# A hybrid decoder layer on eight cores: other queue orders on all engines, the scan in place, and 25 products of constants

### What is the reference?

```
hm = rms_norm(x, g_mix) * (1 + sc_m) + sh_m          # six vectors: silu(c) @ w_ada + b_ada
xr, yg, u, v = split(hm @ w_in)
xc  = causal_conv(xr, conv_state, conv_w)            # width 4
r, i = sigmoid(block_diag(xc, w_ra)), sigmoid(block_diag(xc, w_ri))
log_a = LRU_C * r * log_sigmoid(lru_l);  a = exp(log_a)
h   = scan(a, sqrt(-expm1(2 * log_a)) * i * xc)      # h[t] = a[t] h[t-1] + b[t]
rg_out = h * gelu(yg)
sg_out = u * (tril(w_s) @ layer_norm(v) + b_s)       # chunks of 128 tokens
merged = concat(rms_norm(rg_out, g_rg), rms_norm(sg_out, g_sg))
x = x + gt_m * (merged @ w_out)
hf = rms_norm(x, g_ffn) * (1 + sc_f) + sh_f
x = x + gt_f * (square(relu(hf @ w_ff1)) @ w_ff2)
y = rms_norm(x, g_final)                             # SEQ 1024, D_MODEL 1024, D_FF 4096, all f32
```

### Which lines change?

The queues of TensorE, ScalarE and VectorE are put into another order, and some slots and banks change with them. The scan writes over its own input `xc` in place of `rr`; its first half becomes a step of its own, `term`. ScalarE's `gate_values` is cut into `gate_r` and `gate_i`, and `decays` leaves `square_a` and the table load to the caller. VectorE takes the additions of squares, the reciprocals and the decay's series in other places. The recurrent half is normed, merged and multiplied with the output weights ahead of the other half. TensorE gets 25 products of the constant tile `mean_x` with itself (128 columns each) into bank 5 between its first strips. The slots and banks that change:

```diff
-          (("sc_f", 1), 0), (("sh_f", 0), 1), (("sh_f", 1), 3), (("yg", 0), 0), (("u", 0), 1), (("out", 0), 3),
-          (("out", 1), 2), (("ff", 0), 4), (("ff", 1), 0), (("ff", 2), 1), (("ff", 3), 5), (("ff", 4), 6),
+          (("sc_f", 1), 0), (("sh_f", 0), 1), (("sh_f", 1), 3), (("yg", 0), 0), (("u", 0), 2), (("out", 0), 1),
+          (("out", 1), 3), (("ff", 0), 4), (("ff", 1), 0), (("ff", 2), 2), (("ff", 3), 5), (("ff", 4), 6),
...
-          ("v0", (6,)), ("v1", (7,)), ("gr3", (3, 4, 5)), ("sh_f", (6,)), ("gi3", (3, 4, 5)), ("vt", (2,)),
-          ("vts", (7,)), ("yg0", (0,)), ("yg1", (1,)), ("u0", (0,)), ("u1", (1,)), ("mixs", (6,)), ("mix", (2,)),
-          ("ss_sg", (7,)), ("out", (3, 4, 5)), ("ss_rg", (6,)), ("ss_o", (0,)), ("y", (3, 4, 5)), ("gt_f", (1,)),
-          ("ss_y", (2,))]
+          ("v0", (6,)), ("v1", (7,)), ("gr3", (3, 4, 5)), ("sh_f", (6,)), ("gi3", (3, 4, 5)), ("vt", (0,)),
+          ("vts", (1,)), ("yg0", (2,)), ("yg1", (7,)), ("u0", (0,)), ("u1", (2,)), ("ss_rg", (0,)), ("mixs", (1,)),
+          ("mix", (6,)), ("out", (3, 4, 5)), ("ss_sg", (1,)), ("ss_o", (2,)), ("y", (3, 4, 5)), ("gt_f", (1,)),
+          ("ss_y", (0,))]
```

The rest, engine by engine (GpSimd, TensorE, ScalarE, VectorE), indented eight places less than in the file and without unchanged stretches:

```diff
         b = j % 2
         pool.wait_ge(S["scan_done"], j + 1)
-        g.tensor_copy(RG[:, j, 0:CHUNK], rr[:, b, SEQ - CHUNK:SEQ])
-        g.tensor_copy(RG[:, j, CHUNK:OWN], rr[:, b, SCAN_SMP:SCAN_SMP + TB])
-        g.tensor_copy(tails[:, j, 6:7], rr[:, b, SEQ - 1:SEQ])
-        g.tensor_copy(tails[:, j, 7:8], rr[:, b, SCAN_SMP + TB - 1:SCAN_SMP + TB]).then_inc(S["h_kept"], 1)
+        g.tensor_copy(RG[:, j, 0:CHUNK], xc[j][:, SEQ - CHUNK:SEQ])
+        g.tensor_copy(RG[:, j, CHUNK:OWN], xc[j][:, SCAN_SMP:SCAN_SMP + TB])
+        g.tensor_copy(tails[:, j, 6:7], xc[j][:, SEQ - 1:SEQ])
+        g.tensor_copy(tails[:, j, 7:8], xc[j][:, SCAN_SMP + TB - 1:SCAN_SMP + TB]).then_inc(S["h_kept"], 1)
...
+    def warm(n):
+
+        for _ in range(n):
+            mm(bank_at(5)[:, 0:P], mean_x[:], mean_x[:], start=True, stop=True)
+
...
     pe.wait_ge(S["consts_set"], 8)
+    warm(10)
     pe.wait_ge(S["silu_ready"], 1)
+    warm(4)
     scale_strips(0)
+    warm(3)
     scale_turn(0)
+    warm(5)
     scale_strips(1)
+    warm(3)
+    scale_turn(1)
     inputs(0, 0)
-    scale_turn(1)
+    scale_strips(2)
     inputs(1, 0)
-    scale_strips(2)
+    scale_turn(2)
     inputs(0, 1)
-    scale_turn(2)
     inputs(1, 1)
+    scale_strips(3)
     inputs(0, 2)
-    scale_strips(3)
-    inputs(0, 3)
     scale_turn(3)
     inputs(1, 2)
+    inputs(0, 3)
     scale_strips(4)
     inputs(1, 3)
     scale_turn(4)
-    inputs(0, 4, 5)
+    inputs(0, 4)
     inputs(1, 4)
+    inputs(0, 5)
+    inputs(1, 5)
     sum_x(0)
     sum_x(1)
-    inputs(1, 5)
+    inputs(0, 6)
     sum_x(2)
-    inputs(0, 6, 7)
     vector_half("sh_m", 0)
+    inputs(0, 7)
     vector_half("sh_m", 1)
     inputs(1, 6, 7)
...
     inputs(2, 0)
     shift_turn()
-    inputs(2, 1, 2)
+    inputs(2, 1, 2, 3)
     vector_half("gt_m", 0)
+    inputs(2, 4)
     pe.wait_ge(S["gates_in"], 16)
     pe.wait_ge(S["consts_set"], 13)
-    inputs(2, 3)
     gate_product("gr", 0, 0)
     vector_half("gt_m", 1)
     gate_product("gi", 1, 0)
-    inputs(2, 4, 5)
+    inputs(2, 5)
     gate_product("gr", 0, 1)
     inputs(2, 6)
...
     inputs(2, 7)
     vector_half("sc_f", 0)
-    inputs(3, 0, 1, 2, 3)
+    inputs(3, 0, 1, 2)
     gate_product("gr", 0, 2)
-    inputs(3, 4)
+    inputs(3, 3)
     gate_product("gi", 1, 2)
-    inputs(3, 5, 6, 7)
+    inputs(3, 4, 5, 6, 7)
...
     v_by_token("vt", 0, CHUNK)
+    vector_half("sh_f", 1)
     v_by_token("vts", CHUNK, TB)
-    vector_half("sh_f", 1)
     project_pair("yg", 0)
     project_pair("yg", 1)
     project_pair("u", 0)
     project_pair("u", 1)
+    sum_own("ss_rg", sq_own[:, JB:KD, :], JB, mean_h, {0: (S["rg_sq"], 1)})
     mix_tokens("mixs", 1, TB)
     mix_tokens("mix", 0, CHUNK)
-    sum_own("ss_sg", sq_own, JB, mean_h, {0: (S["sg_sq"], 1)})
     claim(pe, "out")
-    for k0, name in ((JB, "merged_sg"), (0, "merged_rg")):
+    for k0, name in ((0, "merged_rg"), (JB, "merged_sg")):
         for o in range(KD):
             if o % 4 == 0:
...
                     pe.wait_ge(S[name], k - k0 + 1)
                 last = mm(out_tile(o), w[:, k, P * (o % 4):P * (o % 4) + P], merged[:, k, :],
-                          start=k == JB and o % 3 == 0, stop=k == JB - 1, skip_group_check=True)
-            if k0 == 0:
+                          start=k == 0 and o % 3 == 0, stop=k == KD - 1, skip_group_check=True)
+            if k0 == JB:
                 last.then_inc(S["out_full"], 1)
-        if k0 == JB:
-            sum_own("ss_rg", sq_own[:, JB:KD, :], JB, mean_h, {0: (S["rg_sq"], 1)})
+            elif o == 3:
+                sum_own("ss_sg", sq_own, JB, mean_h, {0: (S["sg_sq"], 1)})
...
-    scale_x(0)
-    scale_x(1)
-    square_x(0)
-    square_x(1)
-    for q in (1, 2):
-        square_x(2 * q)
+    for q in range(3):
         scale_x(2 * q)
         scale_x(2 * q + 1)
+        square_x(2 * q)
         square_x(2 * q + 1)
     square_x(6)
+    scale_x(6)
     square_x(7)
-    scale_x(6)
     scale_x(7)
...
-    def gate_values(j):
+    def gate_r(j):
         b = j % 2
         if j >= 2:
-            act.wait_ge(S["h_kept"], j - 1)
-        for name, dst, bias in (("gr", rr, half_ra), ("gi", ig, half_ri)):
-            when_full(act, f"{name}{j}")
-            s.activation(groups(dst[:, b, 0:3 * GG], GG), three(f"{name}{j}", GG), ACT.Tanh,
-                         bias=bias[:, j:j + 1], scale=0.5).then_inc(S["gate_act"], 1)
-            act.wait_ge(S["gate_act"], 2 * j + 1 + (name == "gi"))
-            act.sem_inc(free_of(f"{name}{j}"), 1)
+            act.wait_ge(S["q_done"], j - 1)
+        when_full(act, f"gr{j}")
+        s.activation(groups(rr[:, b, 0:3 * GG], GG), three(f"gr{j}", GG), ACT.Tanh, bias=half_ra[:, j:j + 1],
+                     scale=0.5).then_inc(S["r_done"], 1)
+        act.wait_ge(S["r_done"], j + 1)
+        act.sem_inc(free_of(f"gr{j}"), 1)
+
+    def gate_i(j):
+        b = j % 2
+        if j >= 2:
+            act.wait_ge(S["term_done"], j - 1)
+        when_full(act, f"gi{j}")
+        s.activation(groups(ig[:, b, 0:3 * GG], GG), three(f"gi{j}", GG), ACT.Tanh, bias=half_ri[:, j:j + 1],
+                     scale=0.5).then_inc(S["i_done"], 1)
+        act.wait_ge(S["i_done"], j + 1)
+        act.sem_inc(free_of(f"gi{j}"), 1)
     def decays(j):
         b = j % 2
         act.wait_ge(S["lam_step"], LAM_STEPS)
+        if j >= 2:
+            act.wait_ge(S["scan_done"], j - 1)
         s.activation(aa[:, b, 0:SCAN_W], rr[:, b, 0:SCAN_W], ACT.Exp, scale=decay[:, j:j + 1],
                      bias=decay[:, j:j + 1]).then_inc(S["decay_done"], 1)
...
         s.activation(rr[:, b, 0:SCAN_W], rr[:, b, 0:SCAN_W], ACT.Tanh, scale=decay_n[:, j:j + 1],
                      bias=decay_n[:, j:j + 1]).then_inc(S["act_chain"], 1)
+
+    def square_a(j):
+        b = j % 2
         act.wait_ge(S["ix_done"], j + 1)
         s.activation(ig[:, b, 0:SCAN_W], aa[:, b, 0:SCAN_W], ACT.Square).then_inc(S["act_chain"], 1)
-        table_of(ACT.Sqrt)
     def roots(j):
         b = j % 2
...
     first_tap(0)
     first_tap(1)
-    gate_values(0)
+    gate_r(0)
+    gate_i(0)
     decays(0)
+    gate_r(1)
+    square_a(0)
+    gate_i(1)
+    table_of(ACT.Sqrt)
     roots(0)
+    first_tap(2)
     table_of(ACT.Tanh)
-    gate_values(1)
     decays(1)
-    first_tap(2)
+    square_a(1)
+    gate_r(2)
+    gate_i(2)
+    table_of(ACT.Sqrt)
     roots(1)
     table_of(ACT.Tanh)
-    gate_values(2)
     decays(2)
+    square_a(2)
     first_tap(3)
+    table_of(ACT.Sqrt)
     roots(2)
     table_of(ACT.Tanh)
     with_shift(vT, vT, T_V, ACT.Identity, S["v_scaled"], S["v_done"])
-    gate_values(3)
+    gate_r(3)
+    gate_i(3)
     decays(3)
     act.wait_ge(S["v_done"], 2 * JB)
...
         when_full(act, use)
         s.activation(v_tok[0:r, i, :], bank_of(use)[0:r, :], ACT.Copy).then_inc(free_of(use), 1)
+    square_a(3)
+    table_of(ACT.Sqrt)
     roots(3)
...
+    act.wait_ge(S["h_kept"], JB)
+    act.wait_ge(S["rg_done"], 1)
+    s.activation(sq_own[:, JB:KD, :], RG[:], ACT.Square).then_inc(S["rg_sq"], 1)
+    root("ss_rg", N_RG)
     act.wait_ge(S["sg_done"], 2 * JB)
     s.activation(sq_own[:, 0:JB, :], SG[:], ACT.Square).then_inc(S["sg_sq"], 1)
     root("ss_sg", N_SG)
-    act.wait_ge(S["rg_done"], 1)
-    s.activation(sq_own[:, JB:KD, :], RG[:], ACT.Square).then_inc(S["rg_sq"], 1)
-    root("ss_rg", N_RG)
...
-    gain_in(0)
-    sample_gain(0)
-    gain_in(1)
-    sample_gain(1)
-    for d in (15, 13, 11, 9, 7, 5, 3):
-        step(v.scalar_tensor_tensor(ser, ser, 1.0 / d, s2, ALU.add, ALU.mult))
+    for q in range(3):
+        gain_in(q)
+        sample_gain(q)
     add_square(1)
-    step(v.scalar_tensor_tensor(ser, ser, 1.0, s1, ALU.add, ALU.mult))
-    step(v.tensor_scalar(low, raw_l, 0.0, None, ALU.min))
```

(105 more changed lines are left out.)

### What does the profiler show before the change?

The page is one execution under the profiler, slowest core; times in us unless marked ns, Lnnn a source line. Parts: engine busy times, 40 slices in busy tenths (PEclk is TensorE's granted clock), DMA queues, the critical chain, the costliest instruction groups (busy, mean ns, idle before and its releaser), DMA issues.

```text
span 322.5 us, 5697 instructions; the slowest of 8 cores (318.8 to 322.5 us)
## 1 busy us (share of the span) xinstructions
PE 284.9 (88%) x2166; PEld 237.6 (74%) x2166; DVE 127.5 (40%) x301; ACT 82.5 (26%) x119; POOL 10.4 (3%) x43
## 2 busy tenths in 40 slices
PE   1489899999598796999659799999999999999992
PEld 0356565555355466779559799999999989899991
DVE  3044458285524739438840444111111111211146
ACT  2145652024844474479010130000000000000001
POOL 2000000011002001000000000000000000000000
PEclk9997999999969799899958999999999999999997
DMA  7999999999946007079999999987787885850001
GB/s 166 304 327 320 353 316 329 319 334 352 331 185 260 2 0 262 0 270 318 325 313 334 338 348 337 350 302 268 265 290 269 295 278 198 291 205 3 0 2 69
DMA packets 12747, 79.25 MB, mean 246 GB/s; under 512 B 1440, under 2 KB 3632, under 8 KB 6704
## 3 DMA queue, kind: packets, MB, share of 16 engines
q1 hardware_dynamic: 12400, 78.51, 72.1%
q10 hardware_dynamic: 288, 0.35, 0.3%
q0 software_dynamic: 32, 0.02, 0.0%
HBM read 78.02 MB, written 0.85 MB: 245 GB/s over the span
## 4 chain that ended last, share of the span: by engine, by line
PE 73%; DVE 9%; issue 6%; ACT 5%; DMA 4%; SPq 1%; DVEq 1%; ACTq 0%
PE psum L627 19%; PE psum L643 18%; PE psum L429 12%; PE psum L604 6%; PE psum L476 5%; PE psum L448 5%; PE psum L487 4%; DMA xin<-x 4%; DVE xc L958 2%; PE psum L516 2%; DVE rs L1019 1%; ACT L669 1%; DVE row L928 1%; DVE ig L994 1%; SPq L305 1%
## 5 line engine op out<-in xcount | busy, mean ns | idle before, releaser
L429 PE MATMUL psum<-hm,w_xr_sb 128*128 128x344 f32 x192 | 66.5, 496 | 0.2 <-issue 0.2
L627 PE MATMUL psum<-hf,ring 128*128 128x138 f32 x512 | 63.2, 280 | 0.0
L627 PEld LDWEIGHTS psum<-hf,ring 128*128 128x128 f32 x512 | 61.5, 189 | 0.8 <-issue 0.8
L643 PE MATMUL psum<-hidden,ring 128*128 128x136 f32 x512 | 61.8, 279 | 0.0
L643 PEld LDWEIGHTS psum<-hidden,ring 128*128 128x128 f32 x512 | 60.4, 190 | 0.1
L429 PEld LDWEIGHTS psum<-hm,w_xr_sb 128*128 128x128 f32 x192 | 39.0, 209 | 23.1 <-issue 8.9
L1157 DVE TENSOR_TENSOR pre<-psum,rs 128x272 f32<-128x272 f32 x16 | 7.1, 442 | 81.9 <-PE psum L627 81.7
L814 ACT ACTIVATE sq_own<-x 128x408 f32<-128x408 f32 (+1 forms) x3 | 1.5, 506 | 120.0 <-DVE x L1033 120.0
L487 PE MATMUL psum<-hm,ring 128*128 128x138 f32 x192 | 25.1, 294 | 2.8 <-DVEq L966 2.8
L487 PEld LDWEIGHTS psum<-hm,ring 128*128 128x128 f32 x192 | 24.5, 200 | 3.9 <-issue 3.8
L476 PE MATMUL psum<-xc,gates_sb 128*128 128x346 f32 x48 | 18.2, 521 | 6.2 <-ACTq L732 3.6
(11 more groups left out here) (134 smaller groups left out, 207.6 us busy)
## 6 DMA issues: line engine op xcount, KB each, us to landing
ring<-pieces SPq DMA_DIRECT2D x32, 1024.0 KB, 10.0
ring<-pieces SPq DMA_DIRECT2D x15, 2048.0 KB, 18.8
xin<-x SPq DMA_DIRECT2D x8, 516.0 KB, 15.5
ring<-scales SPq DMA_DIRECT2D x8, 512.0 KB, 12.6
w_xr_sb<-w_xr SPq DMA_DIRECT2D x8, 256.0 KB, 18.9
x<-x SPq DMA_DIRECT2D x1, 544.0 KB, 19.7
y<-y_out SPq DMA_DIRECT2D x2, 272.0 KB, 2.1
gates_sb<-gates SPq DMA_DIRECT2D x1, 512.0 KB, 19.3
```

The lines of the kernel that those rows point to most:

```text
L429: last = mm(bank[:, i, :], w_xr[:, k, P * j:P * j + P], hm[:, k, XG * i:XG * i + XG], start=k == 0, stop=k == KD - 1)
L627: last = mm(bank_at(6 + b % 2)[:, EXT * c:EXT * c + EXT], w[:, k, P * c:P * c + P], hf[:, k, :], start=k == 0 and (b > 0 or c == 0), stop= ...
L643: last = mm(out_tile(o), w[:, c, P * o:P * o + P], hidden[:, b % 2, c, :], start=b == 0 and c == 0 and o % 3 == 0, stop=final and c == 1, ...
```

### How long did it take before?

| | us |
|---|---|
| median of 3 runs | 323.44 |
| profiled execution, its own time | 324.01 |
| its span, slowest core (core 1) | 322.5 |
| spans of the eight cores | 318.8 to 322.5 |
| PE busy | 284.9 |
| PEld busy | 237.6 |
| DVE busy | 127.5 |
| ACT busy | 82.5 |
| POOL busy | 10.4 |

### Faster or slower?

New time over old: 0.9218, so faster.

| | before | after |
|---|---|---|
| median, us | 323.32 (4 runs; 323.18 to 323.44 without one of 365.57) | 298.03 (4 runs, 297.54 to 298.43) |
| ratio, 95% interval | | 0.9218 [0.9198, 0.9239] |
| span of the slowest core, us | 322.5 | 296.8 |
| mean granted clock, by core | 0.952 to 0.958 | 0.990 to 0.998 |

A forecast was written before the change was run, and what follows sets the result against it. TensorE's queue was taken as the bound from 40 to 188 us. 14.5 us of waits and the clock's 6 us, 0 to 1 us from constants, less 1 us of new waits: 323.4 - 20 = 303.4; predicted 303.5 us, range 298 to 310.

The forecast's parts named there:

- The feed-forward blocks are untouched, so every microsecond counts in full: Last stage, after the last output product at 188.3 us: unchanged, early-fetched weights not starved, so earlier gains count in full.
- The waits, 17.8 us down by 14.5 with 1 us of new ones: TensorE's waits at gates, taps, v and mixer tail: 14.5 of 17.8 us go, against 1 us for new small waits.
- The products behind the waits, 6 us: TensorE products slower behind waits: 4.4 us in measured pairs, 4 us more estimated; 6 us counted as won by the clock.
- The front, 0 to 1 us: Products of constants before the weights arrive, where DMA sets the pace: 0 to 1 us gained.
- The way to the other side, a new wait of 6 us in each of four tiles: VectorE's term and scan, held by late roots, delay TensorE; only the tail's gain left, about 333 us; slower by over 2%: 0.02.

### Why was the prediction right, and what it undersized?

The main cause of the measured outcome: TensorE sets the pace up to the feed-forward blocks, and the new queue orders take 13.6 us of its waits there, which brings back 9.5 us more, since most of the products behind a wait had run at the lower clock; 2.9 us come at the front. Together 26.0 us up to the first feed-forward product (188.11 us before, 162.06 us after), and 25.3 us in the time, 323.3 to 298.0 us.

Four runs, each with one part of the change undone, measure its parts: with the gated-MLP half multiplied first again on TensorE the changed kernel took 307.7 us, with ScalarE reading the gates of tile 1 behind the table load and the root of tile 0 again 306.1 us, with the scan written to its old place 301.0 us, and without the 25 constants 298.5 us. The differences, 9.7, 8.1, 3.0 and 0.5 us, make 21.3 of the 25.3 us if they add up, which no run tried. About 1 us of the 8.1 and of the 3.0 lies ahead of the first gate product, where these two edits do nothing. The rest of the gain is put down to orders that were not undone alone: the taps of tile 2 before the scan of tile 0 (their wait fell from 2.56 to 0.69 us), the turned vector ahead of v (2.79 to 0.55 us), and the front. The slots and banks were not varied alone either; TensorE waits in neither kernel for a weight of the ring after the scale strips.

The measured 298.03 us lies at the very edge of the range of 298 to 310 us, and two of the four runs (297.54 and 297.78 us) fell below it. That the range still held was luck: the way of the gain was right, its size was not.

- **The feed-forward blocks are untouched, so every microsecond counts in full: right.** From the first feed-forward product to the end it was 134.4 us before and 134.7 us after, with no wait for weights.
- **The waits, 17.8 us down by 14.5 with 1 us of new ones: right.** They are down by 13.6 us. Which small waits stay was wrong in part: none at the second gate's products of tile 3 and none at the sum of squares of the gated-MLP half (1 and 1.5 us had been expected); the first gate product, now behind the 13 small steps of the decay, waits 0.3 us; instead 1.3 us for the taps of tile 3, 0.9 us for the release of the convolution's banks, 0.7 us for the taps of tile 2, 0.6 us each for v and for the token mix.
- **The products behind the waits, 6 us: the mechanism right, the size too small.** It was 9.5 us in the traces. The sum took the two pairs that had been laid side by side (4.4 us) and an estimate of 4 us for the others, and then counted 6 us of that 8.4 as won, for which it gave no reason; in fact the clock came back everywhere from the first gate product on, by the profile's PEclk and by the cores' mean, 0.952 to 0.958 before and 0.990 to 0.998 after. That idleness is the cause is shown and not only argued: the kernel before, with 59 products of constants in its six waits and nothing else changed, took 315.5 us against 323.4 us (ratio 0.9783 [0.9707, 0.9859]) at a clock of 0.989 to 0.997, and its 64 output products 7.77 us instead of 10.26 us. The windows of the kernel before tell the level (us of the window, PE busy, then the granted clock as PEclk):

```profile
87.87:91.60 3.73, 3.73 (x7) 2.29 (x8) 1.39 (x1) 0.00 (x0) 0.00 (x0) 0.50 0.96 329
...
167.13:171.00 3.87, 3.87 (x17) 3.87 (x18) 0.67 (x3) 0.00 (x0) 0.00 (x0) 0.50 0.97 309
```

  0.50 is 1.2 GHz, the lower of the two levels, right behind waits of 3.58 us and of 2.19 us; the clock had been at 0.50 already ahead of the second, behind the 4.43 us for the squares. Not every wait costs the clock: the second 64 output products follow a wait of 2.18 us and took 7.77 us, full speed, on all eight cores. The Trainium skill, "TensorE: Matmul & The Clock Gate", section "What's actually happening", says that the low clock is the default and activity is what lifts it; by that rule it does not matter whether the products that fill a wait compute anything, and the run with constants agrees.
- **The front, 0 to 1 us: wrong, it was 2.9 us.** The step counted the products of constants alone, because DMA sets the pace there, and gave the new order nothing. Before, DMA did not set it throughout:

```profile
24.66 0.58 PE L416 MATMUL psum<-pick,strip 128*128 128x2 f32 x4 [1.50 <-DVE strip L852]
25.10 5.41 PE L429 MATMUL psum<-hm,w_xr_sb 128*128 128x344 f32 x12
...
35.57 1.08 PE L407 MATMUL psum<-ring,silu 128*32 128x128 f32 x32
```

  The last strip of the scale vector started at 35.57 us with no wait for its weights, held by TensorE's own queue, which had waited 1.50 us for a copy that stood behind an addition and the decay's series on VectorE, and had then taken 5.41 us for products of 3.73 us; after, it starts at 32.70 us and waits 0.62 us for its weights. That the order brings the front's gain follows from two runs: without the constants the changed kernel took 298.5 us, and the kernel before with the constants alone 322.8 us, ratio 0.9972 [0.9941, 1.0003]. The same two show that on the constants themselves the step was right. The 2.9 us hold for the slowest core of each kernel; in the middle of the cores it was about 2 us.
- **The way to the other side, a new wait of 6 us in each of four tiles: did not come.** TensorE's waits for the tiles' taps and banks are 0.3 to 1.3 us each. That an order of this kind can do such harm is shown by the run with tile 1's gates read late: one misplaced read in ScalarE's queue, one wait of 5.31 us, 8.1 us in the time. The 333 us given for this case left the mixer's tail a gain of 14.4 us (323.4 + 24 - 333); it measured 11.4 us.

The two undersized terms, 3.5 us of clock (9.5 for 6) and 2.4 us of front (2.9 for 0.5), make 5.9 us and account for the 5.5 us between the forecast of 303.5 us and the measured 298.0 us.

### What carries over to other kernels?

Where TensorE sets the pace, look at each of its waits twice when you size an order: at the wait, and at how long the products behind it take; here 13.6 us of waits brought 9.5 us more, though one wait of 2.18 us had cost nothing but itself. Look for the wait's cause in the queue of the engine that ends it: here what held a bank was not the read itself but a table load, a root and another table load that stood ahead of it, and what held the tail was which of two independent halves came first. Products of constants are worth something only if no later wait gives the clock back: at the front they gave 0.5 to 0.7 us, not clear of noise, in the six waits of the kernel before 7 to 8 us. In the kernel after, no product from the first gate product on is slow, so there is nothing left there for them to win.

### What did the runs show of the hardware?

- Short waits can be enough for the lower level, but the same wait does not always bring it. In the kernel before, products behind waits of 2.56 us and 2.79 us ran at a mean granted clock of 0.73 and 0.69, and twelve convolution products behind one of 1.50 us took 5.41 us instead of 3.73 us (0.68). In the same kernel with the 25 constants alone, these twelve took 6.70 us on one core and 3.91 us on another, behind 2.11 us and 2.12 us. And 64 output products behind 2.18 us took 7.77 us on every core (clock 1.00 on the slowest), while the 64 before them, behind waits of 4.43 us and 2.19 us with eight products between them, took 9.8 to 10.3 us. Waits of 1.65 us and less in the kernel after left no slow product behind.
- At the very start the granted clock in the records does not show which products are slow. Windows of the run without the constants: the first six products (14.18 us) and the second six (18.75 us), 3.6 us and 2.0 us long, both at a clock of 1.00 in the seventh column:

```profile
14.20:17.80 3.60, 3.60 (x11) 1.86 (x15) 0.39 (x2) 2.98 (x3) 0.00 (x0) 1.00 1.00 320
18.70:20.70 2.00, 2.00 (x14) 1.36 (x8) 0.42 (x1) 0.00 (x0) 0.00 (x0) 1.00 1.00 298
```

  There the durations have to be read, not the clock.
- A table load took 1.28 us, as the Trainium skill has it in "ScalarE: Activation LUTs", section "What ACT_TABLE_LOAD costs" (about 1283 ns). The next activation began right behind it: loads at 82.53 us and 85.31 us, with a root of 1.07 us between them, and the gate read at 86.71 us. The section adds a drain of about 1380 ns to each switch; no such time shows here, neither ahead of the load at 85.31 us (the root ended at 85.30 us) nor behind it.
